# Expert loop: gate, up and down products as three fp32r matmuls each, weights rounded on ACT and subtracted on DVE

## What was changed

```diff
@@ -168,6 +168,14 @@
         y_e = [work(D) for _ in range(2)]
         assert at[0] <= 9 * D
         lng2, lnb2 = reg_lat[:, 0:D], reg_lat[:, D:2 * D]
+        xgT_hi = [parts_at(f"xgT_hi{i}", "reg_work", (2 + i) * D, [P, KD, P]) for i in range(2)]
+        xgT_lo = [parts_at(f"xgT_lo{i}", "reg_klo", i * D, [P, KD, P]) for i in range(2)]
+        wgu_hi = [parts_at(f"wgu_hi{i}", "reg_x", i * KD * 2 * FF, [P, KD, 2 * FF]) for i in range(2)]
+        wgu_lo = [parts_at(f"wgu_lo{i}", r, 0, [P, KD, 2 * FF]) for i, r in enumerate(("reg_mod", "reg_up"))]
+        wdn_hi = [parts_at(f"wdn_hi{i}", r, w, [P, 2, D]) for i, (r, w) in enumerate((("reg_lat", 2 * D), ("reg_work", 9 * D)))]
+        wdn_lo = [parts_at(f"wdn_lo{i}", r, KD * 2 * FF, [P, 2, D]) for i, r in enumerate(("reg_mod", "reg_up"))]
+        heT_hi = [parts_at(f"heT_hi{i}", "reg_work", 4 * D + (2 + i) * FF, [P, 2, P]) for i in range(2)]
+        heT_lo = [parts_at(f"heT_lo{i}", "reg_lat", 4 * D + i * FF, [P, 2, P]) for i in range(2)]
 
         te_cmp = reg_lat[:, 2 * D:2 * D + E]
         place = reg_lat[:, 4 * D:4 * D + T * E].rearrange("p (t e) -> p t e", e=E)
@@ -350,6 +358,11 @@
         table_done = sem("table_done")
         ld_gu = [sem(f"ld_gu{i}") for i in range(2)]
         ld_dn = [sem(f"ld_dn{i}") for i in range(2)]
+        gu_hi = sem("gu_hi")
+        gu_lo = sem("gu_lo")
+        dn_hi = sem("dn_hi")
+        dn_lo = sem("dn_lo")
+        heT_out2 = sem("heT_out2")
         idx_set = sem("idx_set")
         gathered = [sem(f"gathered{i}") for i in range(2)]
         xgT_done = sem("xgT_done")
@@ -802,7 +815,6 @@
 
                 pe.wait_ge(gathered[b], i * 16 + 16)
                 if not (isinstance(i, int) and i == 0 and b == 0):
-                    pe.wait_ge(xgT_outA, i * 2 + b)
                     pe.wait_ge(xgT_outV, i * 2 + b)
                 rows = xg[b].rearrange("p (q k) -> p k q", k=KD)
                 for half in range(2):
@@ -812,11 +824,12 @@
 
             def hidden(i, b):
 
-                pe.wait_ge(ld_gu[b], i * 32 + 32)
-                pe.wait_ge(xgT_outA, i * 2 + (b + 1))
                 pe.wait_ge(xgT_outV, i * 2 + (b + 1))
                 for k in range(KD):
-                    ins = mm(PS[:, 2 + b, :], xgT[b][:, k, :], wgu[b][:, k, :], k == 0, k == KD - 1)
+                    if k % 4 == 0:
+                        pe.wait_ge(gu_lo, i * 4 + (2 * b + k // 4 + 1))
+                    ins = mm_parts(PS[:, 2 + b, :], xgT_hi[b][:, k, :], xgT_lo[b][:, k, :],
+                                   wgu_hi[b][:, k, :], wgu_lo[b][:, k, :], k == 0, k == KD - 1)
                 ins.then_inc(hid_done, 1)
 
             def turn_hidden(i, b):
@@ -826,12 +839,14 @@
                 ins.then_inc(heT_done, 1)
 
             def down(i, b):
-                pe.wait_ge(heT_out, i * 2 + (b + 1))
-                pe.wait_ge(ld_dn[b], i * 16 + 16)
+                pe.wait_ge(heT_out2, i * 2 + (b + 1))
+                pe.wait_ge(dn_lo, i * 2 + (b + 1))
                 pe.wait_ge(ye_out, i * 2 + (b + 1))
                 for half in range(2):
                     for k in range(2):
-                        ins = mm(PS[:, 6 + half, :], heT[b][:, k, :], wdn[b][:, k, half * 512:(half + 1) * 512], k == 0, k == 1)
+                        cols = slice(half * 512, (half + 1) * 512)
+                        ins = mm_parts(PS[:, 6 + half, :], heT_hi[b][:, k, :], heT_lo[b][:, k, :],
+                                       wdn_hi[b][:, k, cols], wdn_lo[b][:, k, cols], k == 0, k == 1)
                 ins.then_inc(ye_done, 1)
 
             turn_rows(0, 0)
@@ -1008,20 +1023,50 @@
 
             def rows_out(i, b):
                 act.wait_ge(xgT_done, i * 2 + (b + 1))
-                nc.scalar.activation(xgT[b][:, 0:4, :], PS[:, 0, :].rearrange("p (k q) -> p k q", k=4), ACT.Copy).then_inc(xgT_outA, 1)
+                for half in range(2):
+                    nc.scalar.activation(xgT_hi[b][:, half * 4:half * 4 + 4, :],
+                                         PS[:, half, :].rearrange("p (k q) -> p k q", k=4), ACT.Copy).then_inc(xgT_outA, 1)
+
+            def round_gu(i, b):
+
+                act.wait_ge(ld_gu[b], i * 32 + 32)
+                if not isinstance(i, int):
+                    act.wait_ge(hid_done, i * 2 + (b - 1))
+                for half in range(2):
+                    ks = slice(half * 4, half * 4 + 4)
+                    nc.scalar.activation(wgu_hi[b][:, ks, :], wgu[b][:, ks, :], ACT.Copy).then_inc(gu_hi, 1)
+
+            def hidden_hi(i, b):
+                act.wait_ge(heT_done, i * 2 + (b + 1))
+                nc.scalar.activation(heT_hi[b][:], PS[:, 4, 0:2 * P].rearrange("p (k q) -> p k q", k=2), ACT.Copy).then_inc(heT_out, 1)
+
+            def round_down(i, b):
+
+                act.wait_ge(ld_dn[b], i * 16 + 16)
+                nc.scalar.activation(wdn_hi[b][:], wdn[b], ACT.Copy).then_inc(dn_hi, 1)
 
             def silu(i, b):
                 act.wait_ge(hid_done, i * 2 + (b + 1))
                 nc.scalar.activation(sil[b], PS[:, 2 + b, 0:FF], ACT.Silu).then_inc(silu_done, 1)
 
+            act.wait_ge(w_acc, 1)
+            round_gu(0, 0)
             rows_out(0, 0)
+            round_gu(0, 1)
             silu(0, 0)
             rows_out(0, 1)
             with act.Fori(0, rounds) as i:
                 for b in range(2):
+                    hidden_hi(i, b)
+                    round_down(i, b)
+                    round_gu(i + 1, b)
                     silu(i + b, 1 - b)
                     rows_out(i + 1, b)
+            hidden_hi(rounds, 0)
+            round_down(rounds, 0)
             silu(rounds, 1)
+            hidden_hi(rounds, 1)
+            round_down(rounds, 1)
 
             def scale(t):
                 act.wait_ge(weighed, t + 1)
@@ -1372,16 +1417,34 @@
             rounds = dve.value_load(rounds_i[0:1, 0:1], min_val=T - 1, max_val=TILES_MAX // 2 - 1)
 
             def rows_out(i, b):
-                dve.wait_ge(xgT_done, i * 2 + (b + 1))
-                dve_.tensor_copy(xgT[b][:, 4:8, :], PS[:, 1, :].rearrange("p (k q) -> p k q", k=4)).then_inc(xgT_outV, 1)
+                for half in range(2):
+                    ks = slice(half * 4, half * 4 + 4)
+                    dve.wait_ge(xgT_outA, i * 4 + (2 * b + half + 1))
+                    ins = dve_.tensor_tensor(xgT_lo[b][:, ks, :], PS[:, half, :].rearrange("p (k q) -> p k q", k=4),
+                                             xgT_hi[b][:, ks, :].bitcast(F32), ALU.subtract)
+                ins.then_inc(xgT_outV, 1)
+
+            def rest_gu(i, b):
+
+                for half in range(2):
+                    ks = slice(half * 4, half * 4 + 4)
+                    dve.wait_ge(gu_hi, i * 4 + (2 * b + half + 1))
+                    dve_.tensor_tensor(wgu_lo[b][:, ks, :], wgu[b][:, ks, :], wgu_hi[b][:, ks, :].bitcast(F32),
+                                       ALU.subtract).then_inc(gu_lo, 1)
 
             def gated(i, b):
                 dve.wait_ge(silu_done, i * 2 + (b + 1))
                 dve_.tensor_tensor(he[b], PS[:, 2 + b, FF:], sil[b], ALU.mult).then_inc(he_done, 1)
 
             def hidden_out(i, b):
-                dve.wait_ge(heT_done, i * 2 + (b + 1))
-                dve_.tensor_copy(heT[b], PS[:, 4, 0:2 * P].rearrange("p (k q) -> p k q", k=2)).then_inc(heT_out, 1)
+                dve.wait_ge(heT_out, i * 2 + (b + 1))
+                dve_.tensor_tensor(heT_lo[b][:], PS[:, 4, 0:2 * P].rearrange("p (k q) -> p k q", k=2),
+                                   heT_hi[b][:].bitcast(F32), ALU.subtract).then_inc(heT_out2, 1)
+
+            def rest_down(i, b):
+
+                dve.wait_ge(dn_hi, i * 2 + (b + 1))
+                dve_.tensor_tensor(wdn_lo[b][:], wdn[b], wdn_hi[b][:].bitcast(F32), ALU.subtract).then_inc(dn_lo, 1)
 
             def result_out(i, b):
                 dve.wait_ge(ye_done, i * 2 + (b + 1))
@@ -1391,19 +1454,25 @@
                                           scalar=slot_w[:, bass.ds(i * 2 + b, 1)], in1=g2p, op0=ALU.mult, op1=ALU.mult).then_inc(ye_out, 1)
 
             dve.sem_inc(ye_out, 1)
+            rest_gu(0, 0)
             rows_out(0, 0)
+            rest_gu(0, 1)
             gated(0, 0)
             rows_out(0, 1)
             with dve.Fori(0, rounds) as i:
                 for b in range(2):
                     hidden_out(i, b)
+                    rest_down(i, b)
+                    rest_gu(i + 1, b)
                     gated(i + b, 1 - b)
                     rows_out(i + 1, b)
                     result_out(i, b)
             hidden_out(rounds, 0)
+            rest_down(rounds, 0)
             gated(rounds, 1)
             result_out(rounds, 0)
             hidden_out(rounds, 1)
+            rest_down(rounds, 1)
             result_out(rounds, 1)
 
             dve.wait_ge(ld_ln2, 32)
```

## What the kernel has to compute

```python
def _hier_moe(h, w_gr, b_gr, w_er, b_er, w_gate, w_up, w_down):
    ...
    expert_id = g_idx * EXPERTS_PER_GROUP + e_idx
    gates = jnp.sum(jax.nn.one_hot(expert_id, N_EXPERTS, dtype=jnp.float32) * e_w[..., None], axis=1)
    out = jnp.zeros((N, D), jnp.float32)
    for e in range(N_EXPERTS):
        he = jax.nn.silu(t @ w_gate[e]) * (t @ w_up[e])
        out = out + gates[:, e:e + 1] * (he @ w_down[e]).astype(jnp.float32)
    return out.astype(h.dtype).reshape(B, S, D)

def reference(...):
    ...
        h = x * (1.0 + sc2) + sh2
        y = _hier_moe(h, ...)
        x = _layer_norm(DN_ALPHA * x + (1.0 + g2) * y, ln_g[i, 1], ln_b[i, 1])
    return x
```

## Baseline

| what | value |
|---|---|
| median of three runs | 1230.78 us |
| span of the profiled execution | 1227.6 us |
| PE busy, share of the span | 1131.0 us, 92% |
| DVE busy | 607.3 us, 49% |
| ACT busy | 292.8 us, 24% |
| of 800 to 1100 us (inside the loop): PE busy | 300.00 us |
| 900 to 1000 us: DVE, ACT busy; granted clock; DMA share | 24.60, 8.83 us; 1.00; 0.91 |
| transposes of hidden rows (L825), per tile | 0.23 us |
| gating (L1380), hidden copy (L1384), result (L1390), one each per tile on DVE | 0.425, 0.415, 1.284 us |
| gate/up products done to issue of the gate load; from there to issue of the up load (timeline, 867.83, 868.16, 868.82 us) | 0.33, 0.66 us |

### Its profile

How to read it: one execution, slowest core, us unless ns; L and a number is a source line. 1 busy time by engine, 2 the same in 40 slices (tenths; PEclk the granted TensorE clock), 3 DMA queues, 4 the chain that set the end, 5 groups by cost and what they waited for, 6 DMA issues and landing times.

```text
span 1227.6 us, 17502 instructions
## 1 busy us (share of the span) xinstructions
PE 1131.0 (92%) x5806; PEld 813.1 (66%) x5806; DVE 607.3 (49%) x1190; ACT 292.8 (24%) x653; POOL 237.5 (19%) x270
## 2 busy tenths in 40 slices
PE   0999799999999999999999958999999999999962
PEld 0656699999999999997888846454455454545421
DVE  7296456666666565566477772222222222222238
ACT  0432533334333333334221110000000000000102
POOL 1000211111111111114233321112212211211227
PEclk9999899999999999999999965999999999999997
DMA  9977100000000000001112106888988999998755
GB/s 344 333 285 271 48 8 8 6 6 7 6 6 6 13 6 6 6 0 34 36 69 70 69 35 229 282 305 295 324 305 309 325 318 320 343 320 305 279 223 203
DMA packets 128273, 195.27 MB, mean 159 GB/s; under 512 B 33778, under 2 KB 107506, under 8 KB 120306
## 3 DMA queue, kind: packets, MB, share of 16 engines
q1 hardware_dynamic: 117588, 178.08, 42.3%
q0 software_dynamic: 10656, 16.80, 3.8%
HBM read 189.60 MB, written 27.26 MB: 177 GB/s over the span
## 4 chain that ended last, share of the span: by engine, by line
PE 88%; DVE 8%; DMA 2%; issue 1%; ACT 1%; POOLq 0%; DVEq 0%; SPq 0%; POOL 0%; ACTq 0%
PE banks L518 76%; PE banks L647 5%; PE banks L810 3%; DVE reg_mod L1064 2%; PE banks L616 1%; PE banks L825 1%; PE banks L749 1%; PE banks L675 1%; PE banks L528 1%; DMA reg_mod<-in_b_mod_dram 1%; DVE reg_x L1425 0%; DVE reg_up L1420 0%; DVE bn L1421 0%; PE banks L560 0%; DVE bn L1422 0%
## 5 line engine op out<-in xcount | busy, mean ns | idle before, releaser
L518 PE MATMUL banks<-reg_mod,reg_work 128*128 128x512 f32 x432 | 193.6, 598 | 0.9 <-DVE reg_work L1376 0.9
L518 PE MATMUL banks<-reg_up,reg_work 128*128 128x512 f32 x432 | 191.5, 593 | 1.9 <-DVE reg_work L1384 1.6
L518 PE MATMUL banks<-reg_work 128*128 128x64 f32 x1152 | 145.0, 271 | 1.5 <-DVE reg_h L1162 1.4
L518 PEld LDWEIGHTS banks<-reg_work 128*128 128x128 f32 x1152 | 139.0, 192 | 4.4 <-DVE reg_work L1139 1.5
L518 PEld LDWEIGHTS banks<-reg_mod,reg_work 128*128 128x128 f32 x432 | 80.3, 192 | 89.2 <-issue 89.2
L518 PEld LDWEIGHTS banks<-reg_up,reg_work 128*128 128x128 f32 x432 | 79.4, 191 | 88.3 <-issue 86.1
L928 ACT ACTIVATE reg_work<-banks,neg_max 128x128 f32<-128x128 f32 (+7 forms) x128 | 94.9, 742 | 179.0 <-DVE neg_max L1129 170.4
L1139 DVE COPY reg_work<-banks 128x512 f32<-128x512 f32 (+1 forms) x192 | 100.0, 547 | 52.6 <-PE banks L647 52.5
L1380 DVE TENSOR_TENSOR reg_work<-banks,reg_work 128x256 f32<-128x256 f32 x36 | 15.3, 425 | 214.3 <-ACT reg_work L1015 214.3
L1129 DVE TENSOR_REDUCE neg_max<-banks 128x1 f32<-128x128 f32 (+7 forms) x128 | 96.9, 757 | 35.6 <-PE banks L518 33.2
L1015 ACT ACTIVATE reg_work<-banks 128x256 f32<-128x256 f32 x36 | 13.8, 384 | 353.4 <-PE banks L518 353.4
(11 more groups left out here) (258 smaller groups left out, 1692.6 us busy)
## 6 DMA issues: line engine op xcount, KB each, us to landing
reg_mod<-in_w_gate_dram SPq DMA_DIRECT2D x18, 1024.0 KB, 5.9
reg_mod<-in_w_up_dram SPq DMA_DIRECT2D x18, 1024.0 KB, 8.2
reg_mod<-in_w_down_dram SPq DMA_DIRECT2D x18, 1024.0 KB, 7.0
reg_up<-in_w_gate_dram SPq DMA_DIRECT2D x18, 1024.0 KB, 5.8
reg_up<-in_w_up_dram SPq DMA_DIRECT2D x18, 1024.0 KB, 8.1
reg_up<-in_w_down_dram SPq DMA_DIRECT2D x18, 1024.0 KB, 7.1
reg_up<-in_w_mod_dram SPq DMA_DIRECT2D x16, 1024.0 KB, 5.8
reg_x<-in_x_dram SPq DMA_DIRECT2D x2, 2048.0 KB, 14.3
```

The costliest lines, as they stand in the source:

```text
L518: return nc.tensor.matmul(o, a, b, start=start, stop=stop, skip_group_check=True)
```

## Forecast, written ahead of the run

A two-tile cycle through gate/up load, rounding, subtraction, gating and products was to bound the kernel: 23.5 us, 11.75 us per tile, 0.3 us over the old pitch, adding 10 us over 34 tiles; predicted 1240 us, between 1208 and 1262.

## Timing with the edit

Run time went up by 4.2%.

The changed kernel takes 1283.9 us, the median of four runs (1273.44 to 1288.23), against 1230.99 us before: the ratio is 1.0415, with a 95% interval of 1.0372 to 1.0458. It is slower by 53 us. The profiled execution is the shortest of the four, 1273.44 us, with a span of 1271.7 us.

What follows compares the result with a forecast made beforehand.

Steps and rivals of the forecast that it cites:

- What PE saves: PE in the loop: gate/up products fall from 6.87 to 5.5 us, down from 3.44 to 2.8; 9.4 us per tile.
- What ACT and DVE are given: Loop, 2,048 columns: ACT's rounding about 1.9 us, a DVE subtraction about 2.3 us; DVE 10.5 us per tile.
- The cycle: Loop, gate/up products through load, rounding, subtractions, gating and row remainders to products again: 23.5 us for two tiles.
- the load: Gate/up load in the cycle: 8.2 us to landing; about 2.5 us sooner would give about 1200 us.
- the issue: Gate/up load's issue after the products, in the cycle: 0.33 us to the issue, 0.65 us to the second one.
- the subtractions: DVE's two subtractions of gate and up in the cycle: 4.6 us.
- the handovers: Handovers between the stages of the two-tile cycle: some 0.5 us.
- The granted clock: PE in the loop, on the slow side: its idle 2.3 us per tile may cost granted clock; no size given.
- Start and end: Parts of the kernel before and after the loop: their changes roughly cancel.
- the old pitch: PE's work per tile before the change: 11.43 us; the new pitch was put 0.3 us over it.

## Looking back

### Why the prediction named the right cycle and a time that was far too low

The change is slower because the rounding and the subtraction of gate and up stand between their load and their products, in buffers of which there are only two, and so close a cycle: products of a tile, load into the freed buffer, rounding, subtraction, gating, row remainders, products of the tile after next. With only the gate/up loads left out the changed kernel took 1194.35 us instead of 1283.9, faster than the 1230.75 us before. PE's waits in that cycle lower its granted clock on top, which cost another 27 of the 53 us: this is the step that the prediction left out of its sum.

- *What PE saves.* The prediction had gate/up products at 5.5 us instead of 6.87 and down products at 2.8 instead of 3.44. That was right: 5.5 to 5.75 us at full clock and 2.77 us. With the down products alone split the kernel took 1215.15 us, so splitting pays where nothing is waited for; with only rows, gate and up split it took 1274.53 us, so the loss is theirs.
- *What ACT and DVE are given.* It had 1.9 us for rounding and 2.3 us for subtracting 2,048 columns, and 10.5 us per tile for DVE. Measured were 1.91 and 2.29 us. DVE's total was too high: the terms named for it add up to 10.3 us, and DVE was busy for 9.5 us per tile with the loads left out. It did not matter, since DVE was not the limit.
- *The cycle.* It had 23.5 us for two tiles. With PE kept busy by products that nobody reads, at full clock, one turn measured 23.79 us: products 5.75, issue 0.81, load 9.12, rounding 1.95, subtractions 4.41, gating 0.42, row remainders and handover 1.33. Each of these steps was in the sum, and the total came out near in part because misses offset each other: the load was 0.9 us and the products 0.25 us longer than forecast, the issue, the subtractions and the handovers shorter. The pitch over the loop was 11.91 us in this kernel, where 11.75 had been forecast. In the changed kernel the load took 9.3 or 9.4 us instead of 8.2, and with the loop's gathers left out 8.1 to 8.4 us, so the longer load goes with the gathers.
- *The granted clock: the step that failed.* The prediction said that PE's idle 2.3 us per tile "may cost granted clock", and put nothing for it into the sum and little into the range. In fact the idle time comes in lumps: at one place the profile shows 3.14 us ahead of the transposes of hidden rows and 0.75 us behind them. After it the clock is 0.51 for six microseconds, and the products that follow are those of the cycle. They took 8.49 us instead of 5.75, and this turn of the cycle 26.87 us. That happened, with 7.1 to 8.6 us, to the gate/up products of 8 of 34 tiles in the profiled execution, 16.7 us in all, and since the cycle sets the pitch it lengthened the loop. Behind 8 other idle stretches, ahead of the transposes of gathered rows, the lower clock fell on the down products, outside the cycle. Keeping PE busy with eight small products per tile took the time from 1283.9 to 1256.73 us: the clock cost 27 us, half of the loss. The Trainium skill, "TensorE: Matmul & The Clock Gate", section "HAM oscillation — how this bites in real kernels", describes a loop in which the wait for a transfer makes each round of products start at the lower clock. The trace agrees that slow products follow such waits (3.14 and 0.75 us, then products 0.43 us apart), but here it was not every round: the gate/up products of 8 of the 34 tiles were slow.
- *Start and end.* They were said to cancel. They did not: at full clock the first gate load of the loop was issued 1.3 us later than before (769.22 against 767.95 us), and from the last gate load to the reading back of the results it took 42.7 us instead of 37.3. This makes 6.7 us.

With PE kept busy the loss is 26.0 us: 33 pitches of 11.91 instead of 11.34 us make 18.6 us, start and end 6.7 us. Forecast were 10 us in all: the prediction took 11.43 us for the old pitch, from one tile, where the loop's mean was 11.34, had 11.75 for the new one, and nothing for start and end. The rest of the 53 us, 27 us, is the clock.

*What was not the cause.* The gathers of rows landed late (8.3 us from issue between 850 and 1100 us, instead of 4.7) and ended 24 us of PE's idle time, but with the gathers of the loop left out the kernel still took 1269.5 us and PE waited for the gating instead, with the clock at 0.930. DVE's total work was not it either: with 2.3 us less of it per tile (down not split) the kernel took 1274.53 us. Not settled is how the load's length divides into its own transfers and what it meets, and which executions meet more of the lower clock: the four of the changed kernel spread from 1273.44 to 1288.23 us. And no run took the gating alone out of the cycle. The attempt to do so, ACT and DVE gating before they treat the weights, made a cycle of one tile, 13.5 us long, out of rounding, subtraction, products and transposes, and the kernel took 1311.39 us.

### What to carry to other kernels

Work put between a load and its use lengthens the time for which a buffer is bound; with two buffers add up load, preparation and use, and whatever stands behind the preparation in an in-order engine, and compare the sum with two pitches before you count what the busiest engine saves. Where that sum is the larger, as here, PE waits in lumps, and products behind a lump can run at the lower clock: price them at both levels (24 products took 5.75 us here, and up to 8.6), because they can lie in the very cycle that sets the pitch. Split only the products whose preparation has slack: here down alone gained 15.6 us, where down together with gate and up lost 53.

### What the runs showed of the hardware

A GpSimd instruction that starts while DVE subtracts 2,048 columns with both inputs in SBUF was held up here until DVE's end. In the timeline of the changed kernel:

```profile
954.75 2.29 DVE L1447 TENSOR_TENSOR wdn_lo<-reg_mod,wdn_hi 128x2048 fp32r<-128x2048 f32 x1 [0.61 <-ACT wdn_hi L1046]
955.70 1.39 POOL L1602 COPY idx_now<-idx_u 128x1 uint32 x1
956.96 4.49 DVE L1432 TENSOR_TENSOR wgu_lo<-reg_mod,wgu_hi 128x2048 fp32r<-128x2048 f32 x2
957.04 2.25 POOL L1603 COPY dst_now<-dst_u 128x1 uint32 x1
```

A copy of 128 numbers, 0.2 us long before the change, takes 1.39 us and ends at 957.09, where DVE's subtraction ends (957.04); the next takes 2.25 us. Of GpSimd's 71 copies of this kind, all 36 that began under such a subtraction ended within 0.05 us of the end of one; the others took 0.2 us at the median. The issue of a scatter takes 2.7 us at the median (1.0 before). The Trainium skill, "SBUF — State Buffer", section "Who interferes with whom", says that a DVE instruction with two SBUF inputs contends with a GpSimd instruction that reads SBUF; the trace agrees. It held back the issues of gathers and scatters; how much of the gathers' later landing comes from it is not shown, and without gathers in the loop the kernel was still slower than before by 39 us.

And PE with more work was faster: with eight needless products per tile the loop's clock was 1.00 instead of 0.90 to 0.95, and the kernel took 27 us less.
